# One meeting per stage, odd input weights in two regions, and three pieces of work or waiting in other stages

## The diff under test

There is one meeting behind each stage in place of two. SyncE clears the semaphores of a stage after its own part of the next stage, so no name may be used by two neighbouring stages (two were renamed). A last meeting stands behind the last stage.

The eight loads of modulation weights are issued by SyncE in the setup stage; the condition vectors are loaded to another buffer. Tile 0's sum of squares, root and reciprocal for the norm of layer 0 are computed in the modulation stage.

The weights `od_w_in` of the odd layer are kept in two regions. The 768 columns for q, k and v are loaded at the end of the expert loop of layer 0, by one transfer (3 MB) in place of three (9 MB together). The 1,536 other columns are loaded in eight transfers (0.77 MB each) in the norm stage of layer 1, one behind each load of tiles 2 to 9 and ahead of the store of the tile before. In the same stage the rows of modulation for the latent tokens are loaded by SyncE behind the first tile, no longer by ScalarE, and the load of tile 1 does not wait for them.

The waits for the last stores of `MixOut` (the residual `xs` and the normalised rows `hs`) are taken by SyncE, GpSimd and ScalarE in `Route`, each ahead of what needs them.

```diff
@@ -22,7 +22,8 @@
 EVEN_IN = 3 * HALF
 HEADS, KVH, DH = 8, 2, 64
 QW, KVW = HEADS * DH, KVH * DH
-ODD_IN = QW + 2 * KVW + 3 * HALF
+QKV = QW + 2 * KVW
+ODD_IN = QKV + 3 * HALF
 ROPE = DH // 4
 NE, TOPK, DE = 64, 6, 256
 SCALE_ROUTED = 2.5
@@ -116,8 +117,7 @@
 
         eng.drain().then_inc(self.stage_done, 1)
         eng.wait_ge(self.stage_done, 5 * n)
-        if n % 2 == 0:
-            eng.drain()
+        eng.drain()
 
 
 def wait_some(eng, sem, value):
@@ -239,21 +239,23 @@
 class Setup(Stage):
 
 
-    def __init__(self, m):
+    def __init__(self, m, modulation):
         super().__init__(m)
+        self.modulation = modulation
         self.made, self.loaded = self.signals("setup", "made loaded")
 
     def sync(self, sp):
         m, io = self.m, self.m.io
-        sp.dma_start(m.st[:, 0:KT], io["c"].rearrange("o (p k) -> (o p) k", k=KT)).then_inc(self.loaded, 16)
-        sp.dma_start(m.st[:, KT:2 * KT], io["c_ctx"].rearrange("(p k) -> p k", k=KT)).then_inc(self.loaded, 16)
+        sp.dma_start(m.kv[:, 0:KT], io["c"].rearrange("o (p k) -> (o p) k", k=KT)).then_inc(self.loaded, 16)
+        sp.dma_start(m.kv[:, KT:2 * KT], io["c_ctx"].rearrange("(p k) -> p k", k=KT)).then_inc(self.loaded, 16)
+        self.modulation.load_weights(sp)
 
     def act(self, act):
         m = self.m
         act.wait_ge(self.loaded, 32)
         act.wait_ge(self.made, 1)
         self.nc.scalar.activation(m.cond[:, :, 0:2].rearrange("p k c -> p c k"),
-                                  m.st[:, 0:2 * KT].rearrange("p (c k) -> p c k", c=2), ACT.Silu)
+                                  m.kv[:, 0:2 * KT].rearrange("p (c k) -> p c k", c=2), ACT.Silu)
 
     def pool(self, pool):
         m, nc = self.m, self.nc
@@ -299,11 +301,14 @@
     def bank_row(self, at):
         return self.m.mx[:, at:at + BANK]
 
+    def load_weights(self, sp):
+
+        w = self.m.io["ada_w"][self.layer].rearrange("(p k) n -> p k n", k=KT)
+        for k in range(KT):
+            sp.dma_start(self.chunk(k), w[:, k, 0:self.COLS]).then_inc(self.pair[k // 2], 16)
+
     def sync(self, sp):
         m, io, L = self.m, self.m.io, self.layer
-        w = io["ada_w"][L].rearrange("(p k) n -> p k n", k=KT)
-        for k in range(KT):
-            sp.dma_start(self.chunk(k), w[:, k, 0:self.COLS]).then_inc(self.pair[k // 2], 16)
         for s in range(4):
             part = slice(32 * s, 32 * s + 32)
             sp.dma_start(self.bank_row(self.BIAS_AT)[part, :], bcast(io["ada_b"][L, s * BANK:(s + 1) * BANK], 32)).then_inc(self.rows, 16)
@@ -315,6 +320,8 @@
 
     def act(self, act):
         m, L = self.m, self.layer
+        self.norm.square(act, 0)
+        self.norm.root(act, 0)
         act.wait_ge(self.ready, 1)
         for s in range(4):
             act.dma_start(m.modrow[L, 1:2, s * BANK:(s + 1) * BANK],
@@ -348,8 +355,10 @@
         half = slice(2 * 32, 4 * 32)
         v.scalar_tensor_tensor(row[half, :], row[half, :], 1.0, self.bank_row(self.GAIN_AT)[half, :],
                                ALU.add, ALU.mult).then_inc(self.ready, 1)
+        self.norm.variance(dve, 0)
         dve.wait_ge(self.spread, 2)
         v.tensor_copy(m.bc[:, D:2 * D], m.ps[:, BANK:3 * BANK])
+        self.norm.inverse(dve, 0)
 
 
 class NormIn(Stage):
@@ -364,14 +373,14 @@
         self.mods, self.x_new, self.squared, self.varied, self.rooted = self.signals("norm", "mods x_new squared varied rooted")
         self.hready, self.transposed, self.hta, self.htd = self.signals("norm", "hready transposed hta htd")
         self.rows, self.rows_out, self.mods_ctx = self.signals("in", "rows rows_out mods_ctx")
-        self.layer = layer
+        self.layer, self.first = layer, 1 if layer == 0 else 0
         self.xl = [self.own(f"tile_move{i}") for i in range(2)]
         self.xs = [self.own(f"tile_move{2 + i}") for i in range(2)]
-        self.wl = self.own(f"in_w")
+        self.wl, self.rest = self.own("in_w"), self.own("in_rest")
         if layer == 0:
             self.win, self.cols, self.tiles = EVEN_IN, [(HALF, HALF)], range(NT)
         else:
-            self.win, self.cols, self.tiles = ODD_IN, [(0, QW), (QW, 2 * KVW)], range(NT)
+            self.win, self.cols, self.tiles = QKV, [(0, QW), (QW, 2 * KVW)], range(NT)
 
     def weights(self):
         return self.m.w[:, 0:KT * self.win].rearrange("p (k n) -> p k n", k=KT)
@@ -427,10 +436,12 @@
                 sp.wait_ge(self.hready, t - 1)
                 if L:
                     sp.wait_ge(self.xs[t % 2], 16 * (t // 2))
-            if L and t == 1:
-                sp.wait_ge(self.mods, 48)
             if L or t >= 2:
                 self.load_tile(sp, t)
+            if L and t == 0:
+                self.load_rows(sp, 0, self.mods)
+            if L and t >= NT - KT:
+                self.fetch_rest(sp, t - (NT - KT))
             if t == 1:
                 if L == 0:
                     sp.wait_ge(self.mods, 64)
@@ -441,14 +452,21 @@
             self.store_x(sp, NT - 1)
             for i in range(2):
                 sp.wait_ge(self.xs[i], 16 * NT // 2)
-
-    SHARES = range(KT * ODD_IN // SLOT)
+            sp.wait_ge(self.rest, 16 * KT)
+
+    SHARES = (0,)
+
+    def odd_weights(self):
+        return self.m.io["od_w_in"][0].rearrange("(p k) n -> p k n", k=KT)
 
     def fetch_share(self, sp, i):
 
-        win = self.m.io["od_w_in"][0].rearrange("(p k) n -> p (k n)", k=KT)
-        part = slice(i * SLOT, (i + 1) * SLOT)
-        sp.dma_start(self.m.w[:, part], win[:, part]).then_inc(self.wl, 16)
+        sp.dma_start(self.weights(), self.odd_weights()[:, :, 0:QKV]).then_inc(self.wl, 16)
+
+    def fetch_rest(self, sp, k):
+
+        at = KT * QKV + k * 3 * HALF
+        sp.dma_start(self.m.w[:, at:at + 3 * HALF], self.odd_weights()[:, k, QKV:]).then_inc(self.rest, 16)
 
     def store_x(self, sp, t):
         m = self.m
@@ -466,19 +484,12 @@
 
     def act(self, act):
         m, a = self.m, self.nc.scalar
-        if self.layer:
-            self.load_rows(act, 0, self.mods)
         for t in range(NT + 2):
-            if t < NT:
-                x = m.st[:, (t % 2) * D:(t % 2 + 1) * D]
+            if self.first <= t < NT:
                 if self.layer:
                     act.wait_ge(self.x_new, t + 1)
-                else:
-                    act.wait_ge(self.xl[t % 2], 16 * (t // 2 + 1))
-                act.drain()
-                a.activation(m.mx[:, LT * QW:LT * QW + D], x, ACT.Square, accum_out=m.ss[:, t:t + 1]).then_inc(self.squared, 1)
-                act.wait_ge(self.varied, t + 1)
-                a.activation(m.rstd[:, t:t + 1], m.rstd[:, t:t + 1], ACT.Sqrt).then_inc(self.rooted, 1)
+                self.square(act, t)
+                self.root(act, t)
             if 1 <= t <= NT:
                 u = t - 1
                 act.wait_ge(self.transposed, u + 1)
@@ -491,6 +502,31 @@
                     b = self.row_bank(u, i)
                     last = a.copy(self.row_out(u, i), m.bank(b, part[1]))
                 last.then_inc(self.rows_out, 1)
+
+    def square(self, act, t):
+
+        m = self.m
+        if self.layer == 0:
+            act.wait_ge(self.xl[t % 2], 16 * (t // 2 + 1))
+        act.drain()
+        junk = 7 * D if t < self.first else LT * QW
+        self.nc.scalar.activation(m.mx[:, junk:junk + D], m.st[:, (t % 2) * D:(t % 2 + 1) * D], ACT.Square,
+                                  accum_out=m.ss[:, t:t + 1]).then_inc(self.squared, 1)
+
+    def root(self, act, t):
+        m = self.m
+        act.wait_ge(self.varied, t + 1)
+        self.nc.scalar.activation(m.rstd[:, t:t + 1], m.rstd[:, t:t + 1], ACT.Sqrt).then_inc(self.rooted, 1)
+
+    def variance(self, dve, t):
+        m = self.m
+        dve.wait_ge(self.squared, t + 1)
+        self.nc.vector.tensor_scalar(m.rstd[:, t:t + 1], m.ss[:, t:t + 1], 1.0 / D, EPS, ALU.mult, ALU.add).then_inc(self.varied, 1)
+
+    def inverse(self, dve, t):
+        m = self.m
+        dve.wait_ge(self.rooted, t + 1)
+        self.nc.vector.reciprocal(m.rstd[:, t:t + 1], m.rstd[:, t:t + 1])
 
     def row_bank(self, t, i):
         return 4 + 2 * (t % 2) + i
@@ -520,10 +556,9 @@
                     v.tensor_tensor(self.yin(t), self.yin(t), m.gt[:, c * D:(c + 1) * D], ALU.mult)
                     dve.drain()
                     v.tensor_tensor(x, x, self.yin(t), ALU.add).then_inc(self.x_new, 1)
-                dve.wait_ge(self.squared, t + 1)
-                v.tensor_scalar(m.rstd[:, t:t + 1], m.ss[:, t:t + 1], 1.0 / D, EPS, ALU.mult, ALU.add).then_inc(self.varied, 1)
-                dve.wait_ge(self.rooted, t + 1)
-                v.reciprocal(m.rstd[:, t:t + 1], m.rstd[:, t:t + 1])
+                if t >= self.first:
+                    self.variance(dve, t)
+                    self.inverse(dve, t)
                 if t >= 2:
                     dve.wait_ge(self.transposed, t - 1)
                 dve.drain()
@@ -549,7 +584,7 @@
             if t >= 1:
                 u = t - 1
                 if u == 0:
```

(59 more changed lines are left out.)

## The program it belongs to

```python
for l in range(DEPTH):                                   # DEPTH = 2
    sh1, sc1, gt1, sh2, sc2, gt2 = modulation(c, ada_w[l], ada_b[l])   # silu(c) @ w + b, in six parts
    h = modulate(rms_norm(x, norm1_g[l]), sh1, sc1)      # the same for the context tokens with c_ctx
    if even:
        y = even_mixer(h, ev_w_in[e], ev_w_s[e], ev_b_s[e], ev_w_out[e])
    else:
        y, yc = odd_mixer(h, hc, od_w_in[o], ...)        # od_w_in: 1024 x (768 for q, k, v and 1536 for the convolution)
    x = x + gt1 * y
    h2 = modulate(rms_norm(x, norm2_g[l]), sh2, sc2)
    x = x + gt2 * moe(h2, ...)                           # routed experts + shared expert
```

## Where the time went without the edit

| what | value |
|---|---|
| time, median of 3 runs | 3076.85 us (3069.62 to 3076.96) |
| profiled execution, its own time | 3067.5 us |
| its span in the trace | 3065.6 us |
| TensorE busy | 2827.5 us (92% of the span) |
| VectorE busy | 1120.5 us (37%) |
| ScalarE busy | 1187.3 us (39%) |
| GpSimd busy | 976.5 us (32%) |
| DMA, mean rate over the span | 231 GB/s |
| mean granted TensorE clock | 0.968 of full speed |

### One profiled run, no edit

How to read it: one execution, slowest core, us unless ns; L and a number is a source line. 1 busy time by engine, 2 the same in 40 slices (tenths; PEclk the granted TensorE clock), 3 DMA queues, 4 the chain that set the end, 5 groups by cost and what they waited for, 6 DMA issues and landing times. The chain is left out here.

```text
span 3065.6 us, 44515 instructions
## 1 busy us (share of the span) xinstructions
PE 2827.5 (92%) x12375; PEld 1227.0 (40%) x12376; DVE 1120.5 (37%) x1821; ACT 1187.3 (39%) x1333; POOL 976.5 (32%) x951
## 2 busy tenths in 40 slices
PE   4999999898999999999939998889889999999995
PEld 1455544443333333333315544445433333333332
DVE  2313125523333333333326723745513333333332
ACT  1210112213555555555522003742125555555550
POOL 1100010065555555455510000100165555455450
PEclk8999999899999999999979999999899999999997
DMA  8430266437988889999676002023178899999985
GB/s 336 179 153 1 113 230 236 168 117 276 360 293 297 278 290 325 375 372 325 176 249 220 12 0 59 1 77 141 39 283 294 305 365 351 377 376 366 356 305 184
DMA packets 152619, 709.59 MB, mean 231 GB/s; under 512 B 38402, under 2 KB 39710, under 8 KB 95836
## 3 DMA queue, kind: packets, MB, share of 16 engines
q1 hardware_dynamic: 91348, 539.96, 44.7%
q0 software_dynamic: 58160, 157.64, 19.5%
q10 hardware_dynamic: 3032, 11.02, 1.0%
HBM read 622.55 MB, written 121.51 MB: 243 GB/s over the span
## 5 line engine op out<-in xcount | busy, mean ns | idle before, releaser
L2008 PE MATMUL ps<-arena,bc 128*64 x2224 | 981.6, 594 | 18.5 <-DVE bc L2102 10.1
L2009 PE MATMUL ps<-ht,bc 128*64 128x512 f32 x2224 | 981.8, 594 | 0.0
L1967 POOL DMA_INDIRECT bc<-h,kv x580 | 585.7, 1010 | 210.0 <-issue 177.3
L2068 ACT COPY ht<-arena 128x2048 f32 x282 | 521.9, 1897 | 154.1 <-issue 91.7
L2008 PE MATMUL ps<-arena,st 128*64 x1112 | 511.1, 603 | 22.5 <-issue 14.8
L2008 PEld LDWEIGHTS ps<-arena,bc 128*64 128x64 f32 x2224 | 294.6, 137 | 575.4 <-issue 573.3
L2009 PE MATMUL ps<-ht,st 128*64 128x512 f32 x1112 | 511.1, 603 | 0.0
L2102 DVE STREAM_TRANSPOSE bc<-bc 128x1024 f32<-128x1024 f32 x141 | 290.5, 2061 | 36.2 <-DMA bc<-h,kv 36.2
L2009 PEld LDWEIGHTS ps<-ht,bc 128*64 128x64 f32 x2224 | 294.6, 137 | 0.0
L2008 PEld LDWEIGHTS ps<-arena,st 128*64 128x64 f32 x1112 | 154.4, 139 | 343.5 <-issue 343.5
L2082 ACT COPY ht<-arena 128x2048 f32 x139 | 264.4, 1902 | 37.0 <-DMA arena<-exp_w_down 33.0
(11 more groups left out here) (259 smaller groups left out, 2982.9 us busy)
## 6 DMA issues: line engine op xcount, KB each, us to landing
arena<-exp_w_gate SPq DMA_DIRECT2D x128, 1024.0 KB, 13.4
arena<-exp_w_up SPq DMA_DIRECT2D x128, 1024.0 KB, 18.4
arena<-exp_w_down SPq DMA_DIRECT2D x128, 1024.0 KB, 17.4
arena<-ada_w POOLq DMA_DIRECT2D x40, 1024.0 KB, 7.0
xres<-st SPq DMA_DIRECT2D x28, 512.0 KB, 2.8
arena<-y SPq DMA_DIRECT2D x28, 512.0 KB, 5.7
y<-gt SPq DMA_DIRECT2D x20, 512.0 KB, 7.6
bc<-h,kv POOLq DMA_INDIRECT x580
```

Of the source, the lines that this page charges most:

```text
L1967: g.indirect_dma_start(out=self.rows(parity)[:, c * 256:(c + 1) * 256], out_offset=None, in_=h2, in_offset=bass.IndirectOffsetOnAxis(ap=m. ...
L2008: te.matmul(out[0:UNIT], lhs[:, 0:UNIT], first, start=start, stop=stop)
L2009: return te.matmul(out[UNIT:P], lhs[:, UNIT:P], second, start=start, stop=stop)
L2068: a.copy(held[:, k], ring[:, k]).then_inc(self.held_gu, 1)
```

## Timing with the edit

New time over old: 0.9941, so faster.

| | before | after |
|---|---|---|
| time, median of 5 runs | 3076.83 us (3069.62 to 3076.96) | 3057.28 us (3053.45 to 3060.53) |
| profiled execution, its own time | 3067.5 us | 3053.45 us |
| its span | 3065.6 us | 3051.7 us |
| TensorE busy | 2827.5 us | 2831.6 us |

The ratio of after to before is 0.9941, 95% interval 0.993 to 0.9953: about 18 us faster (14 to 22 us). The two profiled executions differ by less, 13.9 us of span: that of before took 3067.5 us, 9 us under its median. Busy time has not fallen, so the gain is idle time. The next fence is the timeline of after: three rows that answer to the earlier trace rows, and the start of layer 0's projections (153.75 us) beside them.

What follows compares the result with a forecast made beforehand. Most of the span was taken as bound by TensorE in the expert loops, which the change leaves alone; savings at the seams, 10 + 2 + 3 + 1 = 16 us, gave 3060 us, range 3049 to 3070.

Steps and rivals of the forecast that it cites:

- the term for the stores: Ahead of the first routing: of VectorE's 6.41 us, about 1.4 us is meeting, the rest waiting for stores; 3 us saved.
- The meetings: Seams between stages: one meeting fewer and hidden clears save 2.3 us behind the first expert stage, 0.8 us at ten seams; together 10 us.
- The early modulation weights: Opening, fed by DMA: modulation weights start near 1.7 us in place of 3.90 us, so 2 us should remain.
- Tile 0's root: Opening: computing it ahead of time is probably hidden behind the same transfers as the modulation weights; no separate size given.
- The odd weights: Expert tail of layer 0: two thirds of these weights leave it, saving 1 us, an estimate.
- The eight pieces: Layer 1's input stage: store to next load grows from 7.2 to 10.0 us, TensorE needs 10.49 us plus transposes; counted as nothing.
- The rival: Layer 1's input stage: pieces slow tiles in full (22 us); with stores keeping 3 us at routing, 3086 us; slower given 0.03.

## Review

### Why the prediction was right

The kernel became faster by about 18 us (ratio 0.9941, interval 0.993 to 0.9953; 3057.28 us), and the main cause is the removal of the second meeting with the clears between: the kernel before with that part alone ran at a ratio of 0.9952 (0.9937 to 0.9966), which is 15 of the 18 us. The forecast was 3060 us, from four terms that add up to 16 us. The total and its main mechanism were right. That the sum came out is in part luck: the term for the stores was wrong, and two others were too small.

- **The meetings, forecast 10 us: too small.** The mechanism held. Ten seams gave back 14.6 us between the traces and the end of the program took 2.5 us of it back, since the second expert stage's clears moved behind the last store of the output: 12.1 us, and 15 us (10 to 19) in the run with this part alone. The forecast took 0.8 us for each ordinary seam from one row; the seams gave 0.4 to 2.4 us. They go with the number of semaphores that SyncE cleared between the two meetings, 7 to 28 at these seams and 42 behind each expert loop, at 0.057 us each.
- **The early modulation weights, forecast 2 us: too large.** Between the traces the norm stage of layer 0 ends 2.8 us sooner. With the single meeting alone it already ends 1.5 us sooner (its last copy starts at 154.31 us, at 155.78 us before). So 1.3 us of the 2.8 us belong to the weights and tile 0's root, and the rest to the meetings. Tile 0's root by itself was expected to hide behind the transfers: tile 2's load is still what ScalarE waits for (20.63 us, until 62.64 us; 19.81 us, until 65.35 us, before). No run took the root out alone.
- **The waits for the last stores, forecast 3 us: wrong.** The step said that VectorE's 6.41 us ahead of routing are 1.4 us of meeting and otherwise stores. With the waits put back where they were, VectorE stood 3.65 us there (4.06 us with the whole change), and the kernel's ratio was 0.9943, so moving them is worth nothing that these runs show. What ended last was GpSimd: its stores of the modulation rows landed 6.89 us after their issue, and its drain in the meeting took 3.01 us more. From these stores to the start of routing it was 13.44 us before, and 11.56 us both with the single meeting alone and with the whole change. So what went at this seam is 1.9 us of meeting and clears.
- **The odd weights, forecast 1 us: too small.** The forecast gave no working for this size. The mechanism, less traffic in the expert tail, held. In the three traces with three transfers of 3 MB in the tail, the last two scatters waited 5.5 to 8.3 us for the one ahead, and the last came 4.6 to 7.7 us behind the last scaling. In the three with one transfer it came 2.3 us behind. That is 2 to 5 us in the traces; the times differ by some 5 us (ratio 0.9957 with the three transfers put back), but their intervals overlap. The Trainium skill, "DMA: Bandwidth & Descriptors", section "Queues, rings and completion order", says that each DMA engine goes round-robin between the queues that have work for it. The trace shows only that a scatter, on GpSimd's queue, takes longer beside SyncE's transfers: in before the one issued at 1552.71 us let the next one start at 1565.47 us, 12.8 us later, while the last one of this loop landed 6.2 us after its issue with the whole change. No run here shows the order in which the engines took the two queues.
- **The eight pieces of 0.77 MB of odd weights in layer 1's input stage, forecast 0 us.** Right. The way from a tile's store to the next load grew from 7.2 us to 8.5 us at one tile and from 5.8 to 7.2 us to 8.7 to 9.7 us at the next five. All stay under the 10.0 us of the forecast, and TensorE's 11.21 us per tile still sets the pace. The rival, that the pieces slow each tile in full, did not come.

Too much was put on the stores and the early weights and too little on the meetings and the tail, and the errors cancel: 10 + 2 + 3 + 1 = 16 us against 13.6 + 1.3 + 0 + 2.2 = 17.1 us read between the two traces (meetings 12.1 us at the seams and 1.5 us at the opening).

The traces' spans differ by 13.9 us only, because stages with the same instructions came out up to 2.9 us longer or shorter in the two executions (the first expert loop 2.3 us longer, the attention 2.9 us longer, the second output stage 1.7 us and the second expert loop 1.5 us shorter). Two of these go with the granted clock of TensorE. In before it was 0.50, the lower of its two levels (1.2 GHz), in the first 3 us of the second output stage, after TensorE had stood 2.81 us. In after it was 0.50 from 2022.7 to 2026.4 us, near the end of the attention, and full when the output stage began; TensorE had stood 2.23 us shortly before, as it had in before without a drop. Sixteen products at the end of the attention and the first 64 of the output stage, before:

```profile
2033.42 3.65 PE L1384 MATMUL ps<-arena,kv 128*64 128x512 f32 x16 [0.73 <-ACT arena L1444]
...
2040.74 29.42 PE L1076 MATMUL ps<-arena 128*128 128x512 f32 x64 [2.81 <-SPq L117]
```

and after:

```profile
2022.73 6.12 PE L1420 MATMUL ps<-arena,kv 128*64 128x512 f32 x16 [0.68 <-ACT arena L1480]
...
2031.30 27.73 PE L1113 MATMUL ps<-arena 128*128 128x512 f32 x64 [1.59 <-DVEq L118]
```

The traces of all five kernels that were run with one meeting per stage show the clock of after there (0.69 on average over the last 11 us ahead of the output stage, 0.99 in before). Why it falls earlier in them is open, and no run assigns the other two differences.

### What to carry to other kernels

At a seam where all engines meet, list what each engine does last, drains included, and move only the one that ends last; moving a wait that another engine's drain covers brings nothing. Price a seam by the work that stands in it (here the number of semaphores cleared), not by one seam's idle time. Work put behind a seam, the clears or a drain, is free only where the next stage has slack on that engine, and it reappears behind the last stage. Prefetch into the end of a loop competes with the loop's own last transfers, so only what the next stage needs first should be loaded there.

### What the runs showed of the hardware

GpSimd's drain is long behind its own transfers even after they have landed and their semaphores were waited for: 3.01 us behind four stores of modulation rows, 3.31 us and 6.98 us behind the last scatters of the two expert loops. Its length hardly varied: 3.00, 3.29 to 3.30 and 6.97 us in the traces of all five kernels that keep it there, also where the expert tail had 6 MB more to load. GpSimd's second drain in the same meeting took 0.03 to 0.04 us. With the drain left out of three meetings and the semaphore waits kept, the seams were 14.0 us shorter in all, and the kernel ran at 3042.55 us (ratio to before 0.9907, interval 0.9892 to 0.9922). GpSimd's next drain then took 3.57, 3.29 and 6.97 us, off the path that the other engines wait for.

SyncE cleared a semaphore every 0.057 us: in before, 42 of them from 3019.38 to 3021.72 us.
